# Order of the tokens that TensorE streams in the two SwiGLUs of a decoder layer

### What does this kernel compute?

```python
def swiglu(h, w_gate, w_up, w_down):
    return (jax.nn.silu(h @ w_gate) * (h @ w_up)) @ w_down

x = x + 0.5 * swiglu(rms_norm(x, norm_ffn1[l]), ffn1_gate[l], ffn1_up[l], ffn1_down[l])
h = rms_norm(x, norm_mix[l])
...   # combined projection, attention, RWKV-7 time mixing, gated sum, W_out
x = x + 0.5 * swiglu(rms_norm(x, norm_ffn2[l]), ffn2_gate[l], ffn2_up[l], ffn2_down[l])
return rms_norm(x, norm_final)
```

### What does the change do?

`three` gets an argument `block`. With it, the two moving operands and the PSUM destination are all read or written in another order of tokens: block 1 goes from token 255 down to 0, block 8 or 16 takes blocks of so many tokens in descending order and goes upwards within each. Every product lands in the same place as before. The first SwiGLU's gate and up use block 1 and its down block 8; the second's gate and up use block 16, and its down stays as it was. The chunks with code of their own keep the ascending order (`first_chunk`, `late_pair`, and the second SwiGLU's up 0, which calls `three` without `block`). No wait, tile, transfer or count of instructions is changed.

```diff
+            def backwards(t, block):
+                if block == 1:
+                    return t[:, ::-1]
+                return t.rearrange("p (b t) -> p b t", t=block)[:, ::-1]
+
-            def three(dst, slot, k_, cols, xh, xl, start, stop):
+            def three(dst, slot, k_, cols, xh, xl, start, stop, block=None):
+                if block is not None:
+                    dst, xh, xl = (backwards(t, block) for t in (dst, xh, xl))
                 mm(dst, whi[slot][:, k_, cols], xl, start=start, stop=False)
                 mm(dst, wlo[slot][:, k_, cols], xh, start=False, stop=False)
                 return mm(dst, whi[slot][:, k_, cols], xh, start=False, stop=stop)
...
-            def columns(dst, slot, hh, hl, q=None, ks=range(KD)):
+            def columns(dst, slot, hh, hl, q=None, ks=range(KD), block=None):
...
-                                     hh[:, c], hl[:, c], c == ks[0], c == ks[-1])
+                                     hh[:, c], hl[:, c], c == ks[0], c == ks[-1], block)
...
-                    columns(bank[s], s, hhi_f, hlo_f, q_).then_inc(sg["multiplied"], 1)
+                    columns(bank[s], s, hhi_f, hlo_f, q_, block=16 if f else 1).then_inc(sg["multiplied"], 1)
...
-                                             k0 + c == 0, k0 + c == FT - 1)
+                                             k0 + c == 0, k0 + c == FT - 1, None if f else 8)
```

### Where does the old version spend its time?

One profiled execution on the slowest core, in us unless ns is written; L12 is line 12 of the kernel. 1 busy time (PEld: TensorE's weight loads), 2 busy tenths in 40 slices (PEclk: granted clock), 3 DMA queues, 4 the chain that ended last, 5 costly groups with the idle time before them and its releaser, 6 DMA issues.

```text
span 616.1 us, 14940 instructions
## 1 busy us (share of the span) xinstructions
PE 607.3 (99%) x6454; PEld 592.0 (96%) x6454; DVE 416.6 (68%) x482; ACT 296.6 (48%) x346; POOL 101.7 (17%) x106
## 2 busy tenths in 40 slices
PE   8999999999999999999999999999999999999996
PEld 7999999999999999989999999999999999999996
DVE  5867788765556539997884447978766676665662
ACT  6734554443333275444765545546644444443341
POOL 1116800000111400023205533004000000000130
PEclk9999999999999999999999999999999999999999
DMA  8687655655556426577433233355555566546541
GB/s 288 219 249 222 204 166 176 203 173 197 183 179 197 135 70 205 174 206 169 136 102 111 71 106 105 122 170 189 192 172 192 193 204 204 182 165 209 175 157 68
DMA packets 100734, 105.37 MB, mean 171 GB/s; under 512 B 2276, under 2 KB 98828, under 8 KB 100692
## 3 DMA queue, kind: packets, MB, share of 16 engines
q1 hardware_dynamic: 99380, 101.47, 50.2%
q0 software_dynamic: 1152, 3.02, 2.1%
q10 hardware_dynamic: 160, 0.27, 0.1%
HBM read 103.50 MB, written 1.25 MB: 170 GB/s over the span
## 4 chain that ended last, share of the span: by engine, by line
PE 89%; DVE 5%; DMA 3%; ACT 2%; issue 0%; SPq 0%; DVEq 0%; ACTq 0%
PE two L1483 26%; PE two L1485 24%; PE two L1484 24%; PE two L1479 11%; DVE w_lo L934 3%; DMA w_raw<-in_ffn_up 2%; ACT w_hi L561 1%; DMA w_raw<-in_ffn_gate 1%; PE two L1815 1%; PE two L1759 1%; DVE w_lo L944 1%; PE two L1761 1%; PE two L1760 1%; DVE hlo_f L953 0%; PE two L2089 0%
## 5 line engine op out<-in xcount | busy, mean ns | idle before, releaser
L561 ACT ACTIVATE w_hi<-w_raw 128x2048 fp32r<-128x2048 f32 (+1 forms) x86 | 162.4, 1889 | 242.9 <-PE two L1485 206.4
L934 DVE TENSOR_TENSOR w_lo<-w_raw,w_hi 128x2048 fp32r<-128x2048 f32 (+1 forms) x86 | 200.4, 2330 | 83.4 <-ACT w_hi L561 83.1
L1483 PE MATMUL two<-hlo_f,w_hi 128*128 128x256 f32 x640 | 178.6, 279 | 0.5 <-DVE w_lo L934 0.4
L1484 PE MATMUL two<-hhi_f,w_lo 128*128 128x256 f32 x640 | 178.1, 278 | 0.0
L1485 PE MATMUL two<-hhi_f,w_hi 128*128 128x256 f32 x640 | 178.1, 278 | 0.0
L1483 PEld LDWEIGHTS two<-hlo_f,w_hi 128*128 128x128 f32 x640 | 121.3, 190 | 1.6 <-DVE w_lo L934 1.4
L1484 PEld LDWEIGHTS two<-hhi_f,w_lo 128*128 128x128 f32 x640 | 120.2, 188 | 0.0
L1485 PEld LDWEIGHTS two<-hhi_f,w_hi 128*128 128x128 f32 x640 | 120.1, 188 | 0.0
L1483 PE MATMUL two<-hid_lo_t,w_hi 128*128 128x256 f32 x352 | 98.3, 279 | 0.4
L1485 PE MATMUL two<-hid_hi_t,w_hi 128*128 128x256 f32 x352 | 97.8, 278 | 0.0
L1484 PE MATMUL two<-hid_hi_t,w_lo 128*128 128x256 f32 x352 | 97.8, 278 | 0.0
(11 more groups left out here) (344 smaller groups left out, 976.3 us busy)
## 6 DMA issues: line engine op xcount, KB each, us to landing
w_raw<-in_ffn_up SPq DMA_DIRECT2D x21, 1024.0 KB, 5.1
w_raw<-in_ffn_gate SPq DMA_DIRECT2D x20, 1024.0 KB, 5.2
w_raw<-in_w_in SPq DMA_DIRECT2D x20, 1024.0 KB, 5.0
w_raw<-in_ffn_down SPq DMA_DIRECT2D x16, 896.0 KB, 4.8
w_raw<-in_ffn_down SPq DMA_DIRECT2D x8, 1024.0 KB, 5.1
w_raw<-in_w_out SPq DMA_DIRECT2D x4, 1024.0 KB, 5.1
w_raw<-in_proj_a SPq DMA_DIRECT2D x4, 512.0 KB, 3.3
w_raw<-in_proj_b SPq DMA_DIRECT2D x4, 512.0 KB, 4.0
```

What stands on the lines that cost most here:

```text
L561: nc.scalar.activation(whi[slot][:, 0:kts], raw[slot][:, 0:kts], ACT.Copy).then_inc(sg["hi_ready"], 1)
L934: nc.vector.tensor_tensor(wlo[slot][:, 0:kts], raw[slot][:, 0:kts], whi[slot][:, 0:kts].bitcast(F32), ALU.subtract).then_inc(sg["lo_ready" ...
L1483: mm(dst, whi[slot][:, k_, cols], xl, start=start, stop=False)
L1484: mm(dst, wlo[slot][:, k_, cols], xh, start=False, stop=False)
```

### How long did it take before?

| | |
|---|---|
| time, median of 3 | 615.12 us (612.96 to 619.67) |
| profiled execution: time, span | 617.93 us, 616.1 us |
| granted TensorE clock, mean | 0.999 |
| busy: PE, PEld, DVE, ACT, POOL | 99%, 96%, 68%, 48%, 17% of the span |
| DMA, HBM read | 103.50 MB, 170 GB/s over the span |

### What did the forecast say?

TensorE was taken as the bound; 6.6 us in the first SwiGLU, about 1 us already had, and 1.6 us in the second would give 607 to 608 us. Expecting somewhat less saving, it forecast 609.5 us, 599 to 622 us eight times in ten.

### Faster or slower?

The edit cost 1.7% of the run time.

The kernel became slower: 625.6 us median of 10 runs (624.61 to 628.52) against 614.91 us of 10 runs of the kernel before (612.96 to 623.68). The ratio is 1.0169, 95% interval 1.0139 to 1.02. One run of before, the one of 623.68 us, was in the slow state and is left out of the ratio; the nine others lie between 612.96 and 619.67 us. The new runs lie closer together than these nine, and their lowest is 11.65 us above the lowest of before.

The account below looks back on a forecast made before the run.

Parts of the forecast that it names:

- TensorE bounds the kernel: Whole kernel: TensorE holds 89% of the chain that ended last, so only the distance between matmuls can move the time.
- two levels of spacing at one clock: TensorE's matmuls, at granted clock 1.00: 116.3 ns or 111.7 ns each, 4.6 ns apart, seemingly decided by SBUF reads or PSUM writes.
- The new orders may bring the first SwiGLU from the slow level to the fast one and save 6.6 us: First SwiGLU's gate, up and down: 1440 matmuls by 4.6 ns give 6.6 us, about 1 us of it already had.
- 1.6 us from 350 matmuls at the slow level: Second SwiGLU, mostly at the fast level already: its 350 slow matmuls could give 1.6 us more.
- The rival that reading and writing backwards costs one step of 4.6 ns at each of 2400 matmuls: All reordered matmuls: 4.6 ns more on each of 2400, 11 us, ending at 626 us; slower by over 1% had chance 0.18.

### Why was the prediction wrong?

- **TensorE bounds the kernel, and the spacing of its matmuls (from one start to the next) is all that can move: right.** It was 99% busy before and after, the same 6454 matmuls, granted clock 1.00 in every stretch shown, and no new wait of any weight.

- **There are two levels of spacing at one clock: right, slightly mis-sized.** The prediction divided 20 us by the counted matmuls, 116.3 and 111.7 ns; the starts themselves give 117.8 and 113.3 ns, because matmuls already running were counted. The step between them, put at 4.6 ns, is 4.4 ns.

- **The new orders may bring the first SwiGLU from the slow level to the fast one and save 6.6 us: this step failed, and with it the direction.** The prediction took the slow level of the first SwiGLU for something that the order of addresses set, and so for something to be won. A second trace of the unchanged kernel has 113.3 ns from 40 to 132 us, where the first has 117.8: with tokens read upwards both levels occur, and which one holds differs from execution to execution and changes at waits of TensorE. By their times, most executions already had most of what the change was to bring: the median of 614.9 us is 2 us above the fastest, 613.0 us. The traced execution, at 617.93 us, was slower than the median of 615.12 us from which the saving was subtracted. In the second SwiGLU the prediction counted on 1.6 us from 350 matmuls at the slow level; in the trace of before the 960 matmuls that the diff alters there, from 438.50 us on, already take 108.93 us, 113 ns each, and those of its gate and up at 117.8 ns come before them, in the first chunks, which keep their order.

- **The main cause of the slowdown is the order in which the moving operand is read from SBUF: the new orders hold TensorE at 117.8 to 120.0 ns, where ascending reads also have 113.3 ns.** With the reads alone in the new order the kernel took 626.8 us, 1.0173 times the time before (1.0117 to 1.0229); with the PSUM writes alone it took 614.9 us, 1.0001 times (0.9958 to 1.0045). In both traces with the new reads no stretch of the changed stages runs at 113.3 ns: single tokens downwards 117.8 ns, descending blocks of 8 120.0 ns, descending blocks of 16 117.8 ns. With other blocks in the stages (623.0 us, one run) 8 gave 120.0 ns in the first gate and up, and 1 and 16 gave 117.8 ns in the downs: the level goes with the block, not with the stage. Ascending reads can have 117.8 ns too, but here the order sets it: at 555.8 us in the kernel after, where blocks of 16 end and ascending reads begin, the spacing falls to about 113 ns without a wait; and a first gate and up of single tokens downwards at 113.3 ns would take 912 x 4.4 ns = 4.0 us off, while none of the ten times after lies below 624.61 us, about where 613.0 us and the 11.8 us of slower spacing (worked out below) lead.

- **The rival that reading and writing backwards costs one step of 4.6 ns at each of 2400 matmuls, 11 us, ending at 626 us, came nearest.** The prediction gave slower by over 1% a chance of 0.18. The writes had no part in it, and the size agrees partly by luck: the first down lost more than one step, 6.7 ns, and executions that already ran at 117.8 ns lost less. Against a kernel wholly at 113.3 ns the levels cost 912 x 4.4 + 528 x 6.7 + 960 x 4.4 ns = 11.8 us; the fastest runs, 612.96 and 624.61 us, lie 11.65 us apart. The medians lie 10.7 us apart, less by about what executions of the kernel before spend at 117.8 ns. The time after also scatters less (624.6 to 628.5 against 613.0 to 619.7 us); that fits 2400 matmuls that have lost their second level, though only two executions with these reads were traced.

- **Not the downward direction alone.** Ascending blocks of 16, first the even and then the odd ones, ran at 121.3 ns, more than descending blocks of 16. Yet single tokens downwards, a run without a jump, took 117.8 ns, so breaks and direction weren't told apart. Two halves of 128, the upper first, reached 113.3 ns. Descending blocks of 64 and 32 stayed at 117.8 ns in one trace, which ascending reads can have too.

The Trainium skill, "SBUF — State Buffer", section "Door 1: The DMA port swizzle", says that accesses in a row to one 16-byte line run at full bandwidth, with at least two hits to a line. By that all these orders would be equal, since each reads a line's four float32 values one after another; the traces disagree, with 117.8 to 121.3 ns for blocks of 16 and smaller, where ascending reads and blocks of 128 reach 113.3. The same passage of the Trainium skill says that a non-contiguous PSUM pattern slows matmuls significantly; for the orders tried here the measurement is against it (1.0001 for the writes alone).

What stays open: what in TensorE's reading makes 113.3, 117.8, 120.0 and 121.3 ns, whether it is the breaks or the steps downwards, and what at a wait picks one of the two for ascending reads. The 1.6 us that the unchanged part between the first down and the second gate and up lost between the two traced executions, most of it in the combined projection at 117.8 instead of 113.3 ns, isn't put down to the change: the projection has two levels before too, though the trace with the reads alone also has 117.8 ns there. Whether a stage at a higher level makes the next one's worse level likelier wasn't settled.

### What carries over to other kernels?

Let TensorE stream its moving operand in one unbroken ascending run where the matmuls are the bound: single tokens downwards and blocks of 8 or 16 cost 4 to 8 ns on 113 per matmul here, blocks in descending and in ascending order alike, while writing PSUM in the changed orders cost nothing. Before a stage's slow spacing is taken for a property of its code, trace the unchanged kernel a second time: one trace showed one of two levels, and the change was forecast from it. Where all of the time is matmul spacing, read it from consecutive starts, and price a new access pattern per matmul times the number of matmuls.

### What did the runs show of the hardware that was not expected?

- Back-to-back matmuls of 256 fp32r tokens hold discrete spacings for 100 us and longer at a granted clock of 1.00: 113.3 or 117.8 ns with ascending reads. The same program takes either: 60 to 130 us in two traces of the kernel before ran at 117.8 and at 113.3 ns, and the second trace changed level at a wait of TensorE, at 142.2 us.
- The level follows the read order from one matmul to the next few, without a pause: 117.8 to 120.0 ns at 136.6 us, and 117.8 to about 113 ns at 555.8 us, in the trace of the kernel after.
- Smaller blocks don't cost more as such: single tokens downwards (117.8 ns) cost less than descending blocks of 8 (120.0), and ascending blocks of 16, first the even and then the odd ones (121.3), more than either.
